# Router program reordered at both ends, own biases from stacked parts, closing norm inside the experts' program

### Which function is being tuned?

```python
def reference(x, ...):                       # x: (1, 512, 1024) float32
    h = x
    hn = rmsnorm(h, norm1_w)
    proj = hn @ w_in
    att = rmsnorm(neighbourhood_attention(q, k, v, rpb), attn_norm_w)       # 512 wide
    rk = rwkv7_bidir(...)     # ends with a norm per head, ln_w, ln_b, a bonus coef * v, times a gate
    h = h + concatenate([att, rk], axis=-1) @ w_o
    hn = rmsnorm(h, norm2_w)
    h = h + moe(hn, ...)      # 32 experts, 4 for each token
    return rmsnorm(h, final_norm_w)

def moe(x2d, router_w, router_b, w_up, b_up, w_down, b_down):
    logits = x2d @ router_w + router_b
    top_val, top_idx = lax.top_k(logits, 4)
    gates = softmax(top_val)
    # each token: sum over its 4 experts of
    #   gate * (clamped_swiglu(x @ w_up[e] + b_up[e]) @ w_down[e] + b_down[e])
```

### Which lines change?

The squares of the attention norm and the load of ScalarE's square-root table move to the end of the mixer. In the router program the steps of ScalarE and VectorE are listed in another order, TensorE puts one turn and one logits step ahead of the last projection step, half of a copy goes to VectorE, the one-hot masks are made in two halves, and the gates come from exponentials of all 32 logits times the mask. `b_down` is loaded in the router program and split; gates and `b_down` are stacked as (high, low, high) and (high, high, low), so that one product with 96 rows in fp32r stands for the float32 one, and all four are listed ahead of the first expert. In the experts' program the first releases of semaphores are spread over the engines, and SyncE issues four weight loads, waits for the first gather and then issues the rest. The closing norm is part of the experts' program: its loads wait for the last scatter and for GpSimd's end of the overflow check, one of its four sums of squares is made on VectorE, and its junk output goes to PSUM.

```diff
+                if not nxt:
+                    key = ("aO", NPAIR - 1)
+                    act.wait_ge(B.free_sem(key), B.after(it, key))
+                    for t in range(NT):
+                        if t >= 2:
+                            act.wait_ge(asq, t - 1)
+                        act.activation(pT[:, t % 2, :, :].rearrange("p q k -> p (q k)"), att[:, t, :], ACT.Square,
+                                       accum_out=keep["att_ss"][:, t:t + 1]).then_inc(asq, 1)
+                    act.activation(warm[:, :], rec[:, 0, 0:1], ACT.Sqrt)
...
+            pool.wait_ge(an, NT)
             for t in range(NT):
                 h3 = lambda ap: ap.rearrange("p (h v) -> p h v", h=NH)
                 pool.tensor_tensor(h3(VN[:, t, :]), h3(VN[:, t, :]),
                                    coef[:, t, :].unsqueeze(2).to_broadcast([P, NH, HD]), ALU.mult).then_inc(bon, 1)
...
+            pool.wait_ge(bd_hi, 1)
+            third = slice(2 * E, 3 * E)
+            pool.tensor_tensor(bd[third, :], braw[third, :], bd[third, :].bitcast(F32), ALU.subtract).then_inc(bd_lo, 1)
+            pool.wait_ge(bd_lo, 1)
+            pool.wait_ge(gate_hi, 2)
+            pool.tensor_tensor(stk[:, :, E:2 * E], dense[:, :, :], stk[:, :, 0:E].bitcast(F32), ALU.subtract).then_inc(gate_lo, 1)
...
             logits(0)
             part(3, (4, 5))
             turn_h(1)
-            part(3, (6, 7))
+            part(3, (6,))
+            turn_h(2)
             logits(1)
-            turn_h(2)
+            part(3, (7,))
             logits(2)
             turn_h(3)
             logits(3)
...
             act.wait_ge(avar, 1)
             act.activation(ss[:, :], ss[:, :], ACT.Sqrt).then_inc(aroot, 1)
-            split_w(0)
-            split_w(1)
+            for k in range(4):
+                split_w(k)
+                att_hi(k)
             gn_square(0)
+            gn_root(0)
+            split_w(4)
+            split_w(5)
+            rk_hi(0)
             gn_square(1)
-            att_hi(0)
-            att_hi(1)
-            split_w(2)
-            att_hi(2)
-            split_w(3)
-            att_hi(3)
-            for t in range(2, NT):
-                gn_square(t)
-            for t in range(NT):
-                gn_root(t)
-            for k in range(4, KD):
-                split_w(k)
-            rk_hi(0)
+            gn_root(1)
+            split_w(6)
+            split_w(7)
             rk_hi(1)
+            gn_square(2)
+            gn_root(2)
             h_square(0)
+            gn_square(3)
             h_root(0)
             rk_hi(2)
+            gn_root(3)
             h_square(1)
             h_root(1)
             rk_hi(3)
-            take_h(0)
+            take_h(0, 0)
+            take_h(0, 1)
+            take_h(1, 0)
+            take_h(1, 1)
             h_square(2)
             h_root(2)
-            take_h(1)
+            take_h(2, 0)
+            take_h(2, 1)
+            act.wait_ge(bd_in, 48)
+            act.activation(bd[:, :], braw, ACT.Copy).then_inc(bd_hi, 1)
             h_square(3)
+            take_h(3, 0)
             h_root(3)
...
             for t in range(NT):
                 act.wait_ge(topd, t + 1)
-                act.activation(gates[:, t, :], top[:, t, 0:TOPK], ACT.Exp, bias=neg[:, t:t + 1],
-                               accum_out=esum[:, t:t + 1]).then_inc(gex, 1)
+                act.activation(weights[:, t, :], lg[:, t, :], ACT.Exp, bias=neg[:, t:t + 1]).then_inc(gex, 1)
+            act.wait_ge(dnd, 1)
+            for g in (0, 2):
+                act.activation(stk[:, :, E * g:E * g + E], dense[:, :, :], ACT.Copy).then_inc(gate_hi, 1)
...
+            def one_hot(t0):
+
+                two = slice(t0, t0 + 2)
+                ch(dve.tensor_copy(tif[:, two, :], tix[:, two, 0:TOPK]))
+                ch(dve.tensor_tensor(eq[:, two, :, :].rearrange("p t k e -> p (t k) e"),
+                                     expert.unsqueeze(1).to_broadcast([P, 2 * TOPK, E]),
+                                     tif[:, two, :].rearrange("p t k -> p (t k)").unsqueeze(2).to_broadcast([P, 2 * TOPK, E]),
+                                     ALU.is_equal))
+                ch(dve.tensor_reduce(msk[:, two, :], eq[:, two, :, :].rearrange("p t k e -> p t e k"), AX.X, ALU.add))
+                dve.tensor_copy(mskb[:, two, :], msk[:, two, :]).then_inc(mdone, 1)
...
+            centre(0)
             split_w(2)
             att_lo(2)
             split_w(3)
             att_lo(3)
             variance(0)
+            finish_rk(0)
...
             add_h(2)
+            h_norm(2)
             choose(0)
-            h_norm(2)
+            choose(1)
             add_h(3)
-            choose(1)
+            choose(2)
+            take_h(3, 1)
+            one_hot(0)
             h_norm(3)
-            choose(2)
             choose(3)
-            ch(dve.tensor_copy(tif[:, :, :], tix[:, :, 0:TOPK]))
-            ch(dve.tensor_tensor(eq[:, :, :, :].rearrange("p t k e -> p (t k) e"),
-                                 expert.unsqueeze(1).to_broadcast([P, NT * TOPK, E]),
-                                 tif[:, :, :].rearrange("p t k -> p (t k)").unsqueeze(2).to_broadcast([P, NT * TOPK, E]),
-                                 ALU.is_equal))
-            ch(dve.tensor_reduce(msk[:, :, :], eq[:, :, :, :].rearrange("p t k e -> p t e k"), AX.X, ALU.add))
-            dve.tensor_copy(mskb[:, :, :], msk[:, :, :]).then_inc(mdone, 1)
+            one_hot(2)
             dve.wait_ge(gex, NT)
+            ch(dve.tensor_tensor(weights[:, :, :], weights[:, :, :], msk[:, :, :], ALU.mult))
+            ch(dve.tensor_reduce(esum[:, :], weights[:, :, :], AX.X, ALU.add))
             ch(dve.reciprocal(esum[:, :], esum[:, :]))
-            ch(dve.tensor_tensor(gates[:, :, :], gates[:, :, :], esum[:, :].unsqueeze(2).to_broadcast([P, NT, TOPK]), ALU.mult))
-            chosen = eq[:, :, :, :].rearrange("p t k e -> p (t k) e")
-            ch(dve.tensor_tensor(chosen, chosen, gates[:, :, :].rearrange("p t k -> p (t k)").unsqueeze(2)
-                                 .to_broadcast([P, NT * TOPK, E]), ALU.mult))
+            dve.tensor_tensor(dense[:, :, :], weights[:, :, :], esum[:, :].unsqueeze(2).to_broadcast([P, NT, E]), ALU.mult)\
+               .then_inc(dnd, 1)
...
         def first_pe(pe):
+            for f in pro.freed:
+                pe.sem_inc(f, 1)
             for t in range(NT):
-                ins = pe.transpose(psum[6][0:E, P * t:P * t + P], dense[:, t, :], ident[:, :])
+                ins = pe.transpose(psum[6][0:3 * E, P * t:P * t + P], stk[:, t, :].bitcast(F32), ident[:, :])
             ins.then_inc(gT_filled, 1)
             pe_meta(pe, 0, 0, pro, 0, (0, "M"))
+            for f in main.freed:
+                pe.sem_inc(f, 1)
             pe.wait_ge(gT_done, 1)
-            pe.wait_ge(bd_in, 16)
 
             def own_bias(t):
+                if t >= 2:
+                    pe.wait_ge(bd_done, t - 1)
                 for h in range(2):
                     ins = pe.matmul(psum[OWN_BANK[t] + h], gT[:, P * t:P * t + P], bd[:, 512 * h:512 * h + 512],
                                     start=True, stop=True)
                 ins.then_inc(bd_filled, 1)
 
             for t in range(NT):
-                if t < NT - 1:
-                    own_bias(t)
+                own_bias(t)
             pe.wait_ge(gathered, 16)
...
             split_hi(act, 0, 0)
-            split_hi(act, 0, 1)
             own_bias(0)
-            split_hi(act, 0, 2)
             own_bias(1)
+            for j in range(1, 3):
+                split_hi(act, 0, j)
+            for i in range(2):
+                take_hi(act, pro, 0, (0, f"X{i}"), x_hi, i, hi_x)
             split_hi(act, 0, 3)
             own_bias(2)
-            for i in range(2):
-                take_hi(act, pro, 0, (0, f"X{i}"), x_hi, i, hi_x)
-            split_hi(act, 0, 4)
             own_bias(3)
-            for j in range(5, 7):
+            for j in range(4, 7):
                 split_hi(act, 0, j)
             act_sigmoid(act, 0, pro, 0, 0, 0)
...
         @block.sync
         def _(sp):
-            sp.dma_start(bd[:, :], ext["expert_b_down"]).then_inc(bd_in, 16)
+            for r in range(RING):
+                sp.sem_inc(lo_w[r], 2)
+            for r in range(NFIRST):
+                sp.sem_inc(raw_in[r], 32)
+            load_block(sp, 0, 0, True, NFIRST, RAW)
+            sp.wait_ge(gathered, 16)
             sp.dma_start(biasb[:, :], bias_dram).then_inc(bias_in, 16)
             sp.dma_start(selb[:, :, :], ext["c_selb"].bitcast(BF16).rearrange("p (e s) -> p e s", e=E)).then_inc(bias_in, 16)
-            load_block(sp, 0, 0, True, NFIRST)
+            load_block(sp, 0, 0, True, RAW)
...
+            sp.wait_ge(scattered, 16 * E)
+            sp.wait_ge(overflowed, 1)
             ad = acc_dram[0:T, :].rearrange("(t p) d -> p t d", p=P)
             for t in range(NT):
-                sp.dma_start(x[:, t, :], ad[:, t, :]).then_inc(x_in[t], 16)
```

(146 more changed lines are left out.)

103 lines of the change are left out of this document (21 added, 82 removed).

### What did one profiled run look like?

One profiled execution on the slowest core, in us unless ns is written; L12 is line 12 of the kernel. 1 busy time (PEld: TensorE's weight loads), 2 busy tenths in 40 slices (PEclk: granted clock), 3 DMA queues, 4 the chain that ended last, 5 costly groups with the idle time before them and its releaser, 6 DMA issues. The chain is left out here.

```text
span 1739.4 us, 33826 instructions
## 1 busy us (share of the span) xinstructions
PE 1640.4 (94%) x12587; PEld 1331.7 (77%) x12588; DVE 1478.0 (85%) x1715; ACT 1102.5 (63%) x1081; POOL 207.1 (12%) x132
## 2 busy tenths in 40 slices
PE   7999889889696999999999999999999999999993
PEld 6778777778574788888888888888888888888882
DVE  5585678676675799999999999999999999999994
ACT  5533535423324677777777777777777777777772
POOL 0001111010102012111111112111111112111110
PEclk9999999999895999999999999999999999999997
DMA  6231101000437999999999999999999999999993
GB/s 200 77 97 55 36 9 30 13 18 15 142 136 250 321 381 375 370 380 377 376 363 380 378 381 377 368 377 375 384 365 371 377 378 377 363 380 374 382 365 110
DMA packets 207535, 473.06 MB, mean 272 GB/s; under 512 B 18669, under 2 KB 29371, under 8 KB 207259
## 3 DMA queue, kind: packets, MB, share of 16 engines
q1 hardware_dynamic: 197083, 442.48, 69.0%
q0 software_dynamic: 9792, 27.28, 7.0%
q10 hardware_dynamic: 576, 2.10, 0.3%
HBM read 454.09 MB, written 26.08 MB: 276 GB/s over the span
## 5 line engine op out<-in xcount | busy, mean ns | idle before, releaser
L2113 DVE TENSOR_TENSOR moe_w_lo<-w_raw,moe_w_hi 128x2048 fp32r<-128x2048 f32 x384 | 867.5, 2286 | 51.1 <-ACT moe_w_hi L2109 50.2
L2109 ACT ACTIVATE moe_w_hi<-w_raw 128x2048 fp32r<-128x2048 f32 x384 | 735.7, 1917 | 118.6 <-PE bank L2130 114.6
L2127 PE MATMUL bank<-moe_w_hi,moe_x_hi 128*128 128x512 f32 x1024 | 406.4, 397 | 1.0 <-DVE moe_w_lo L2113 1.0
L2130 PE MATMUL bank<-moe_w_lo,moe_x_hi 128*128 128x512 f32 x1024 | 400.6, 391 | 0.0
L2128 PE MATMUL bank<-moe_w_hi,moe_x_lo 128*128 128x512 f32 x1024 | 399.8, 390 | 0.0
L2130 PEld LDWEIGHTS bank<-moe_w_lo,moe_x_hi 128*128 128x128 f32 x1024 | 192.9, 188 | 41.2
L2127 PEld LDWEIGHTS bank<-moe_w_hi,moe_x_hi 128*128 128x128 f32 x1024 | 193.0, 188 | 40.6 <-DVE moe_w_lo L2113 1.2
L2128 PEld LDWEIGHTS bank<-moe_w_hi,moe_x_lo 128*128 128x128 f32 x1024 | 193.2, 189 | 38.3
L2127 PE MATMUL bank<-moe_w_hi,moe_a_hi 128*128 128x512 f32 x512 | 208.8, 408 | 1.4 <-DVE moe_a_lo L2164 1.4
L2130 PE MATMUL bank<-moe_w_lo,moe_a_hi 128*128 128x512 f32 x512 | 200.1, 391 | 0.0
L2128 PE MATMUL bank<-moe_w_hi,moe_a_lo 128*128 128x512 f32 x512 | 199.2, 389 | 0.0
(11 more groups left out here) (337 smaller groups left out, 2074.4 us busy)
## 6 DMA issues: line engine op xcount, KB each, us to landing
w_raw<-in_expert_w_up SPq DMA_DIRECT2D x512, 512.0 KB, 8.5
w_raw<-in_expert_w_down SPq DMA_DIRECT2D x256, 512.0 KB, 8.9
proj_w_raw<-in_w_in SPq DMA_DIRECT2D x36, 384.0 KB, 3.4
mixer_bias_table<-in_att_bias SPq DMA_DIRECT2D x16, 256.0 KB, 2.6
x<-in_w_o SPq DMA_DIRECT2D x8, 512.0 KB, 6.0
sum_rows<-x SPq DMA_DIRECT2D x5, 512.0 KB, 5.3
x<-in_x ACTq DMA_DIRECT2D x4, 512.0 KB, 4.7
x<-in_x SPq DMA_DIRECT2D x4, 512.0 KB, 5.6
```

The lines of the kernel that those rows point to most:

```text
L2109: act.activation(w_hi[:, j % RING, :], raw[:, j % RAW, :], ACT.Copy).then_inc(hi_w[j % RING], 1)
L2113: eng.tensor_tensor(w_lo[:, j % RING, :], raw[:, j % RAW, :], w_hi[:, j % RING, :].bitcast(F32), ALU.subtract)\
L2127: pe.matmul(out, s_hi[:, k, :], w_hi[:, j % RING, w], start=first, stop=False)
L2130: ins = pe.matmul(out, s_hi[:, k, :], w_lo[:, j % RING, w], start=False, stop=ends)
```

### How fast was the old version?

| what | value |
|---|---|
| time, median of 3 | 1742.03 us (1739.72 to 1744.65) |
| the profiled execution: time, span | 1741.16 us, 1739.4 us |
| router program, first to last instruction | about 458.0 to 544.1 us |
| experts' program | about 545.4 to 1719.9 us |
| PE busy in 600 to 1700 us | 1100.0 of 1100.0 us |
| granted clock there, and in 524 to 545, 545 to 563 us | 1.00; 0.60, 0.50 |
| DMA in 600 to 1700 us | 373 GB/s |

### What did the forecast say?

The prediction took the experts' loop to be bound by TensorE, so savings before and after it count one for one: 6 us, 7.5 us and 4.5 us, together 18 us, giving 1724 us, range 1716 to 1732.

### What happened to the run time?

Change in run time: -0.45%.

The changed kernel takes 1734.43 us against 1742.95 us before (medians of 6 runs each): 8.5 us less. The ratio of the runs, which is not the quotient of the medians, is 0.9955, 95% interval 0.9943 to 0.9966, or 5.9 to 9.9 us less. The forecast was 1724 us with a range up to 1732. The profiled execution of the changed kernel has a span of 1733.5 us.

What follows compares the result with a forecast made beforehand.

Steps and rivals of the forecast that it cites:

- its three terms: Router's end 6 us, handover to the first expert 7.5 us, end of the kernel 4.5 us; together 18 us less.
- The router's end: From the last projection to VectorE's end in the router: shorter waits, shorter VectorE work and an earlier start, together 6 us.
- shorter waits for copies: Router's end: with one logits step and one turn moved ahead, TensorE's remaining waits for copies shrink, about 3 to 4 us.
- the earlier start: Router: earlier attention norm and reordered splits start the projection some 5 us sooner; only 1 us of that counted.
- the shorter VectorE work: Router's end: half the one-hot work goes ahead, gates need no 512-wide multiply and reduce; about 2 us more.
- The first expert's start: Handover from router to experts: earlier gather, and last own-bias product off the path; together 7.5 us.
- the first gather issued 3 us earlier and landing 6 us earlier: Handover: without GpSimd's releases and with fewer loads queued ahead, the gather gains this; ScalarE's splits then bound the start.
- the own-bias product leaving the first expert: Handover: the last own-bias product, 1.98 us inside the first expert, leaves the path.
- the premise that TensorE alone bounds the experts: Experts' loop: TensorE is busy without a gap, so time taken before or after it shifts the end one for one.
- the danger that the forecast named: Experts' loop: weight loads held behind the gather arrive too late and eat all gains, 1748 us; chance of slower 0.02.
- The end: Kernel's end: without the barrier the closing loads follow the last scatter's landing, 4.5 us.
- the closing chain itself stays about as long: Kernel's end: the closing work keeps about its length, so the 4.5 us from earlier closing loads counts in full.

### Why was the prediction right in direction and wrong in size?

The changed kernel is faster, 1734.4 against 1743.0 us, for two main reasons: TensorE keeps its clock at the router's end (moving one copy in the kernel before brought 4.2 us there), and the first expert starts earlier (5.0 us of that are left four experts on). The forecast was 1724 us, a gain of 18; 8.5 were measured. The first two of its three terms came out in size, though largely not for the reasons given; part of the second was given back, and the third was mostly eaten inside the change itself.

**The router's end, 6 us forecast, 6.3 found, for another reason.** The forecast gave 3 to 4 us to shorter waits for copies, 1 us to the earlier start and 2 us to the shorter VectorE work. The waits could not give that much: in the stretch that it named, from the second group's logits step, which it took for the last projection, to the end of the last logits, TensorE of the kernel before idles 1.07 us in all. This term is the step that failed; the idle shrank by 0.5 us in the changed kernel, and what paid was the clock. The idle of 1.07 us is for a copy that ScalarE lists behind the squares and the root of the fourth group, and the root waits 0.90 us for VectorE; the granted clock then falls to 0.50, which is 1.2 GHz, and the next three steps take 3.34, 1.95 and 3.60 us where at 1.00 (2.4 GHz) they take 1.94, 1.07 and 1.94. From the start of the first of them to the end of the last, overlaps counted once, that is 8.6 us against 5.1: the clock costs 3.5 us. With that copy alone put ahead of the squares and the root, and nothing else changed, the idle ahead of these steps is 0.34 us, the clock stays at 1.00 through them, the router's stretch goes from 87.1 to 82.9 us, and the kernel takes 0.9984 (0.9974 to 0.9993) of before. TensorE's new order, on the contrary, is worth nothing: with the old order put back alone, the stretch was 80.5 us against 80.8. The Trainium skill, on the page "TensorE: Matmul & The Clock Gate" in the section "What's actually happening", says that the array's clock has two rates, 1.2 and 2.4 GHz, chosen by how busy TensorE has recently been; the granted clock of 0.50 and 1.00 here, and its fall right behind the idle, agree.

VectorE's work behind the last logits did become 1.7 us shorter (7.5 to 5.8), but VectorE begins it 1.4 us after TensorE has delivered where it began at once before, so from TensorE's last step to the router's end only 0.4 us is gained. The other 1.7 us or so come ahead of that step, where the projection starts 8.2 us after the mixer instead of 13.4; no run isolates them, and the stretch varies by 1.0 us. That 6 us was forecast and 6.3 found is therefore luck: the clock, more than half of it, is not in the forecast.

**The first expert's start, 7.5 us forecast, 7.7 found, 5.0 kept.** The forecast had the first gather issued 3 us earlier and landing 6 us earlier, so that ScalarE's splits bound the start, and 2 us from the own-bias product leaving the first expert. Measured from the experts' first VectorE instruction, the gather is issued 0.9 us earlier and lands 3.8 us earlier; TensorE still waits for it, and the first product starts 3.8 us earlier. The own-bias product inside the first expert (1.98 us) is gone, as forecast. The rest, about 2 us, was not in the forecast: the clock rises to 1.00 some 3.5 us after the first product instead of 5.9, and one wait is shorter. So 7.7 us at the second bias product is near the forecast partly by luck.

By the ninth 2.8 us of it are gone (2.1 to 3.1 in the four profiles with the same code there). The step that failed is the premise that TensorE alone bounds the experts, so that an earlier start moves the end one for one. In the first experts of the changed kernel ScalarE's splits of the weights wait 8.1 us for weight loads, VectorE waits for the splits, and TensorE 2.4 us for VectorE. With the 2 MB of own-bias stores left out these waits are gone, and the lead at the ninth bias product is 8.5 us. With the hold of the weight loads removed instead they are gone too, but TensorE starts 4.4 us later, and the lead there is 4.9 us, the same as with the hold. So the danger that the forecast named, weights held behind the gather, did come, though it took 2.8 us and not the whole gain, and it needs the stores' traffic beside it. How much of it the hold makes is not separated: no run has the early gather without the hold. The hold also decides when the gather lands: without it the gather takes 10.9 us from issue to landing instead of 6.5, and the rows are turned 4.4 us later. The page "DMA: Bandwidth & Descriptors" of the Trainium skill, section "Queues, rings and completion order", says that each DMA engine takes turns between the queues that have work for it, a packet at a time; the gather that lands later beside more weight loads, 10.9 us after its issue against 6.5, agrees with that.

**The end, 4.5 us forecast, 0.8 found.** The forecast took the whole time between the landing of the last scatter and the closing loads, 4.3 us by its own rows. The closing loads do follow the last scatter sooner, 6.1 us after its issue instead of 10.3, a gain of 4.2. The step that failed is "the closing chain itself stays about as long": from the first load to the end it went from 15.2 to 18.6 us (18.1 to 18.6 in four profiles, so the gain at the end is 0.8 to 1.4 us). VectorE now squares the second group ahead of the first scaling, and ScalarE's list has the root of the first group behind squares that wait for the third load, so the first scaling starts 8.9 us after the loads are issued instead of 5.0. With the old order and still no barrier the stretch is 16.1 us, and from the last scatter's issue to the end 22.2 instead of 25.5. So the order gave away 2.0 to 2.6 us. The root's place alone is the smaller part of it: with only the root put ahead of those squares the stretch was 17.6 us. The remaining 0.9 us against the kernel before is mostly behind the last scaling (4.1 against 3.4 us to the end); no run isolates it.

**The long loop, nothing forecast, 1.6 us lost.** From the ninth bias product to the last scatter the kernel before and its variant take 995.4 us, the changed kernel and its five variants 997.0 to 997.1. The loss is 0.06 us in every expert (35.66 to 35.72 us in most) at a granted clock of 1.00, and TensorE does not wait for it: about 1.3 of the 1.6 us lie in the matmuls of the second product (by `w_down`), two of whose three groups take 2 ns longer in the mean. One of them, before and changed (us busy, mean ns):

```profile
L2130 PE MATMUL bank<-moe_w_lo,moe_a_hi 128*128 128x512 f32 x512 | 200.1, 391 | 0.0
L2186 PE MATMUL bank<-moe_w_lo,moe_a_hi 128*128 128x512 f32 x512 | 201.0, 393 | 0.0
```

This is real and its cause stays open: the loop's instructions are the same; that buffers or code lie elsewhere in the changed kernel is a suspicion that no run tried.

**Before the router.** The +4.5 us of the profiled pair are within the spread of this stretch, 456.5 to 463.2 us in eight profiles. The squares that were moved there run in ScalarE's long idle at the mixer's end (10.3 us of it are left, 13.4 before), so they need not cost time, but no run isolates them.

In sum, -6.3 - 7.7 + 2.8 + 1.6 - 0.8 gives a gain of 10.4 us in this pair of profiles, against 8.5 measured (5.9 to 9.9 by the interval); the 1.9 us between them are not placed, and the stretch before the router varies by more than that. The forecast's 18 us missed by the 2.8 given back to the weight stream, the 3.4 of the closing chain and the 1.6 of the loop.

### What carries over to other kernels?

In an engine's list, ask of each step whether what stands ahead of it waits for something later than the step needs: one copy behind a root that waited for another engine cost 4.2 us at the router's end, and a closing order with a root behind a square that waited for a later load cost 2.0 to 2.6 us. Read the granted clock beside the busy share; where a busy engine issues half as many instructions, look for the short idle just ahead of it. And before a gain at the head of a long loop is booked one for one, check whether the loads of its first rounds can follow.

### What did the runs show of the hardware that was not expected?

- In this kernel an idle of 1.07 us ahead of 32-column products was followed by a granted clock of 0.50 until past the end of the steps, 8 us later; with idles of 0.34 to 0.55 us in the same place it stayed at 1.00. The shorter idle was worth 0.7 us, the clock 3.5.
- With the four own-bias stores (128 rows of 4 KB each, added to DRAM) in flight, the DMA engines moved 288 GB/s over 15 us, and 371 without them, at the same busy share (1.04 and 1.02).
- The same program reached the end of its mixer at 456.5 to 463.2 us in six profiles of the changed kernel and its variants, with the granted clock falling at different places (first at 245 us in the shortest, at 18 us in the longest). A difference of a few us in one pair of profiles says nothing on such a stretch.
- The loop over the experts took 1.6 us more with the same instructions, in all six profiles, 0.06 us in each expert.
